# RG-LRU convolution from TensorE to GpSimd, with four reorderings, in a hybrid RG-LRU and mLSTM block

## The edit

- The RG-LRU convolution (RC) leaves TensorE and ScalarE. VectorE copies the projection from PSUM to a float32 tile (`rx32`), and GpSimd computes four multiplies and three additions in float32 for each half. ScalarE makes the bf16 copy for the gates (new step RU). The diagonal matrices `dgR` go.
- GA: ScalarE also copies the input gate out of the gates' bank, right behind the first exponential; VectorE then subtracts from that copy.
- RA, the exponentials of the RG-LRU, goes behind the values (VV).
- In the merge the mLSTM side (GM, BM) comes ahead of the RG-LRU side (GR, BR).
- At the start the constants are loaded ahead of the input rows, the first tile's gate chain lies within its first period, and the next rows' squares come ahead of the rows before. The decay's product with the mask moves from step GD to GC. The squares of WO are written to `xs`.

```diff
 def period(t, h, prev, gaps):
+    if not prev:
+        yield ("GA", t, 0, 0)
     yield ("MX", t, h, 0)
...
-    yield ("MZ", t, h, 0)
     yield ("RC", t, h, 0)
+    yield ("MZ", t, h, 0)
+    yield ("RC", t, h, 1)
     yield ("MZ", t, h, 1)
-    yield ("RC", t, h, 1)
     yield ("SC", t, h, 0)
...
+    yield ("RU", t, h, 0)
     yield ("RG", t, h, 0)
     yield from gaps[2]
+    yield ("RU", t, h, 1)
     yield ("RG", t, h, 1)
     yield ("DR", t, h, 0)
-    yield ("RA", t, h, 0)
     yield ("KB", t, h, 0)
     yield ("VV", t, h, 0)
     yield from gaps[3]
     yield ("MO", t, h, 0)
     yield ("KB", t, h, 1)
     yield ("VV", t, h, 1)
+    yield ("RA", t, h, 0)
     yield from gaps[4]
...
 def steps(NT):
+    yield ("DM", -1, 3, 0)
+    yield ("DR", -1, 3, 0)
+    yield ("X1", 0, 0, 0)
     for s in range(NSUB):
-        yield ("X1", 0, 0, s)
+        if s < NSUB - 1:
+            yield ("X1", 0, 0, s + 1)
         yield ("X2", 0, 0, s)
         yield ("X3", 0, 0, s)
-    yield ("DM", -1, 3, 0)
-    yield ("DR", -1, 3, 0)
-    yield ("GA", 0, 0, 0)
...
         elif st == "GA":
-            groups.append((("gi", t), [(v_g, 8 * t + 3), (a_lf, 2 * t + 1)]))
+            groups.append((("gi", t), [(a_lf, 3 * t + 2)]))
...
 def tensor_program(eng):
-            elif st == "RC":
-                b = empty_bank("ru", n)
-                q.wait_ge(v_rxb, n + 1)
-                q.wait_ge(p_hiR, n + 1)
-                q.wait_ge(p_dgR, n + 1)
-                for jj in range(4):
-                    inst = mm(b, dgR[:, s, jj, :], rxb[:, s, jj:jj + T], jj == 0, jj == 3)
-                inst.then_inc(pe_ru, 1)
...
 def scalar_program(eng):
                 q.act(g_lf, bank(BANK["gi", t])[32:36, :], AF.Exp, bias=nbf[:, 0:1], scale=-1.0).then_inc(a_lf, 1)
-                q.wait_ge(a_lf, 2 * t + 1)
+                q.act(g_A, bank(BANK["gi", t])[0:4, :], AF.Identity, bias=bif[:, 0:1]).then_inc(a_lf, 1)
+                q.wait_ge(a_lf, 3 * t + 1)
                 q.act(g_lf, g_lf, AF.Ln, bias=1.0).then_inc(a_lf, 1)
...
-            elif st == "RC":
-                q.wait_ge(pe_ru, n + 1)
+            elif st == "RU":
+                q.wait_ge(p_u, 7 * n + 7)
                 q.wait_ge(pe_rg, 2 * (n - 1))
-                q.act(ubf[:, s, :], bank(BANK["ru", n]), AF.Identity, bias=pv[:, PV_RCB, c:c + 1]).then_inc(a_u, 1)
-                q.wait_ge(v_b, n - 1)
-                q.act(u32[:, s, :], bank(BANK["ru", n]), AF.Identity, bias=pv[:, PV_RCB, c:c + 1]).then_inc(a_u, 1)
+                q.act(ubf[:, s, :], u32[:, s, :], AF.Copy).then_inc(a_u, 1)
...
 def vector_program(eng):
-                q.wait_ge(pe_if, t + 1)
-                q.stt(g_A, bank(BANK["gi", t])[0:4, :], bif[:, 0:1], g_B, ALU.add, ALU.subtract).then_inc(v_g, 1)
+                q.tt(g_A, g_A, g_B, ALU.subtract).then_inc(v_g, 1)
...
                 q.wait_ge(pe_rx, n + 1)
+                q.wait_ge(p_u, 7 * (n - 2) + 7)
                 q.wait_ge(p_hoR, n - 1)
-                q.cp(rxb[:, s, 3:3 + T], bank(BANK["rx", n])).then_inc(v_rxb, 1)
+                q.cp(rx32[:, s, 3:3 + T], bank(BANK["rx", n])).then_inc(v_rx, 1)
...
 def gpsimd_program(eng):
+            elif st == "RC":
+                n = 2 * g + s
+                c = 2 * i + s
+                q.wait_ge(v_rx, n + 1)
+                q.wait_ge(p_hiR, n + 1)
+                q.wait_ge(v_b, n - 1)
+                q.ts(u32[:, s, :], rx32[:, s, 3:3 + T], pv[:, PV_RCW + 3, c:c + 1], pv[:, PV_RCB, c:c + 1],
+                     ALU.mult, ALU.add).then_inc(p_u, 1)
+                for jj in range(3):
+                    q.wait_ge(p_u, 7 * n + 1 + 2 * jj)
+                    q.ts(tap[:], rx32[:, s, jj:jj + T], pv[:, PV_RCW + jj, c:c + 1], 0.0,
+                         ALU.mult, ALU.add).then_inc(p_u, 1)
+                    q.wait_ge(p_u, 7 * n + 2 + 2 * jj)
+                    q.tt(u32[:, s, :], u32[:, s, :], tap[:], ALU.add).then_inc(p_u, 1)
```

More of the change, by code:

```diff
@@ L106, in gap_steps @@
     if h < 3 and t > 0:
-        merge = [(k, t - 1, d, 0) for d in range(KC) for k in ("GR", "GM", "BR", "BM")]
+        merge = [(k, t - 1, d, 0) for d in range(KC) for k in ("GM", "GR", "BM", "BR")]
         share = merge[11 * h:11 * h + 11]
@@ L149, in period @@
         yield ("EH", *prev, 0)
+    if not prev:
+        yield ("GB", t, 0, 0)
     yield ("RX", t, h, 0)
+    if not prev:
+        yield ("GB", t, 1, 0)
     yield ("RX", t, h, 1)
+    if not prev:
+        yield ("GB", t, 2, 0)
     if prev:
@@ L160, in period @@
         yield ("ET", *prev, 0)
+    if not prev:
+        yield ("GC", t, 0, 0)
+    yield ("RC", t, h, 0)
     yield ("MZ", t, h, 0)
-    yield ("RC", t, h, 0)
+    yield ("RC", t, h, 1)
     yield ("MZ", t, h, 1)
-    yield ("RC", t, h, 1)
     yield ("SC", t, h, 0)
     yield from gaps[0]
+    if not prev:
+        yield ("GD", t, 0, 0)
+        yield ("GE", t, 0, 0)
     yield ("QK", t, h, 0)
@@ L222, in steps @@
     yield ("E0", *prev, 0)
-    yield ("GR", p, 0, 0)
+    yield ("GM", p, 0, 0)
     yield ("E1", *prev, 0)
@@ L229, in steps @@
     yield ("RY", *prev, 0)
+    yield ("ET", *prev, 0)
     yield ("RZ", *prev, 1)
     yield ("RY", *prev, 1)
-    yield ("ET", *prev, 0)
-    yield ("GM", p, 0, 0)
+    yield ("GR", p, 0, 0)
+    yield ("BM", p, 0, 0)
     yield ("BR", p, 0, 0)
-    yield ("BM", p, 0, 0)
     for d in range(1, KC):
-        for k in ("GR", "GM", "BR", "BM"):
+        for k in ("GM", "GR", "BM", "BR"):
             yield (k, p, d, 0)
@@ L276, in build @@
     xs = sb("xs", [128, D], BF16)
-    junk = sb("junk", [128, T], BF16)
+    tap = sb("tap", [128, T])
     xnT = sb("xnT", [128, 3, KC, T], BF16)
@@ L299, in build @@
     wif = sb("wif", [128, 8, 36], BF16)
-    dgR = sb("dgR", [128, 2, 4, 128], BF16)
     dgM = sb("dgM", [128, 2, 4, 128], BF16)
-    rxb = sb("rxb", [128, 2, 3 + T], BF16)
+    rx32 = sb("rx32", [128, 2, 3 + T])
     mxb = sb("mxb", [128, 2, 3 + T], BF16)
-    hisR = sb("hisR", [128, KC, 3], BF16)
+    hisR = sb("hisR", [128, KC, 3])
     hisM = sb("hisM", [128, KC, 3], BF16)
@@ L380, in build @@
     st_out = [sem("st_out0"), sem("st_out1")]
-    pe_xT, pe_if, pe_gt, pe_rx, pe_ru, pe_rg, pe_rz = [
-        sem(n) for n in ("pe_xT", "pe_if", "pe_gt", "pe_rx", "pe_ru", "pe_rg", "pe_rz")]
+    pe_xT, pe_if, pe_gt, pe_rx, pe_rg, pe_rz = [
+        sem(n) for n in ("pe_xT", "pe_if", "pe_gt", "pe_rx", "pe_rg", "pe_rz")]
     pe_mx, pe_mc, pe_mz, pe_q, pe_qw, pe_kb, pe_vv, pe_mo = [
@@ L392, in build @@
         sem(n) for n in ("a_c", "a_cb", "a_mz", "a_q", "a_v", "a_to", "a_C", "a_hn", "a_tf", "a_ss2")]
-    v_set, v_ms, v_xnT, v_gst, v_g, v_gx, v_rh, v_wt, v_rxb, v_u, v_b, v_hs, v_hh, v_yr = [
-        sem(n) for n in ("v_set", "v_ms", "v_xnT", "v_gst", "v_g", "v_gx", "v_rh", "v_wt", "v_rxb", "v_u", "v_b",
+    v_set, v_ms, v_xnT, v_gst, v_g, v_gx, v_rh, v_wt, v_rx, v_u, v_b, v_hs, v_hh, v_yr = [
+        sem(n) for n in ("v_set", "v_ms", "v_xnT", "v_gst", "v_g", "v_gx", "v_rh", "v_wt", "v_rx", "v_u", "v_b",
                          "v_hs", "v_hh", "v_yr")]
@@ L400, in build @@
     v_y1, v_y2, v_yT, v_m2, v_ob = [sem(n) for n in ("v_y1", "v_y2", "v_yT", "v_m2", "v_ob")]
-    p_set, p_rstd, p_dgR, p_hoR, p_hiR, p_dgM, p_hoM, p_hiM, p_c0, p_h0, p_scm, p_rs, p_rs2, p_out = [
-        sem(n) for n in ("p_set", "p_rstd", "p_dgR", "p_hoR", "p_hiR", "p_dgM", "p_hoM", "p_hiM", "p_c0", "p_h0",
+    p_set, p_rstd, p_u, p_hoR, p_hiR, p_dgM, p_hoM, p_hiM, p_c0, p_h0, p_scm, p_rs, p_rs2, p_out = [
+        sem(n) for n in ("p_set", "p_rstd", "p_u", "p_hoR", "p_hiR", "p_dgM", "p_hoM", "p_hiM", "p_c0", "p_h0",
                          "p_scm", "p_rs", "p_rs2", "p_out")]
@@ L439, in build @@
         elif st == "RX":
-            groups.append((("rx", n), [(v_rxb, n + 1)]))
-        elif st == "RC":
-            groups.append((("ru", n), [(a_u, 2 * n + 2)]))
+            groups.append((("rx", n), [(v_rx, n + 1)]))
         elif st == "RG":
@@ L448, in build @@
         elif st == "GR":
-            groups.append((("gr", t, i), [(a_tf, 16 * t + 2 * i + 1)]))
+            groups.append((("gr", t, i), [(a_tf, 16 * t + 2 * i + 2)]))
         elif st == "GM":
-            groups.append((("gm", t, i), [(a_tf, 16 * t + 2 * i + 2)]))
+            groups.append((("gm", t, i), [(a_tf, 16 * t + 2 * i + 1)]))
         elif st == "BR":
-            groups.append((("br", t, i), [(v_y1, 8 * t + i + 1)]))
+            groups.append((("br", t, i), [(v_y2, 8 * t + i + 1)]))
         elif st == "BM":
-            groups.append((("bm", t, i), [(v_y2, 8 * t + i + 1)]))
+            groups.append((("bm", t, i), [(v_y1, 8 * t + i + 1)]))
         elif st == "WO":
@@ L708, in tensor_program @@
                 q.wait_ge(ld_wx, 16)
-                q.wait_ge(a_u, 2 * n + 2)
+                q.wait_ge(a_u, n + 1)
                 c = 2 * i + s
@@ L752, in scalar_program @@
                 q.wait_ge(a_ss, k)
-                q.wait_ge(pe_xT, k)
```

(56 more changed lines are left out.)

## What the kernel has to compute

```python
xn = rms_norm(x, g_pre)                       # x: (16, 2048, 1024) float32
r_x, r_z, m_x, m_z, m_o, m_i, m_f, gate_r, gate_m = split(xn @ w_in)

u = causal_dwconv(r_x, rg_conv_w, rg_conv_b)  # 4 taps for each channel
r = sigmoid(headwise(u, rg_w_a) + rg_b_a)
i = sigmoid(headwise(u, rg_w_x) + rg_b_x)
log_a = -8.0 * r * softplus(-rg_lambda)
h_r = scan(h = exp(log_a) * h + sqrt(-expm1(2 * log_a)) * (i * u))
y_r = h_r * silu(r_z)

c = silu(causal_dwconv(m_x, ml_conv_w, ml_conv_b))
q, k, v = heads(c @ w_q), heads(c @ w_k) / 16, heads(m_x @ w_v)   # headwise, 4 heads of 256
i_pre, logf = m_i + ml_b_i, log_sigmoid(m_f + ml_b_f)
h_m = mlstm_chunkwise(q, k, v, i_pre, logf)   # chunks of 128
h_m = groupnorm(sigmoid(m_o) * h_m) * ml_norm_g + ml_skip * c
y_m = h_m * silu(m_z)

y = sigmoid(gate_r) * (y_r @ w_branch_r) + sigmoid(gate_m) * (y_m @ w_branch_m)
out = x + rms_norm(y @ w_out, g_post)
```

## The kernel as it stood

| | before |
|---|---|
| time, median of 3 runs | 1822.35 us |
| time of the profiled execution | 1822.02 us |
| its span, slowest core | 1820.2 us |
| spans of the 8 cores | 1802.9 to 1820.2 us |
| granted TensorE clock, slowest core | 0.947 of full |
| TensorE busy | 1565.1 us, 86% |
| VectorE busy | 1059.0 us, 58% |
| ScalarE busy | 1033.7 us, 57% |
| GpSimd busy | 484.6 us, 27% |
| chain of waits: TensorE, VectorE, ScalarE, GpSimd | 50%, 22%, 12%, 2% |

### Profiler output for the unedited kernel

How to read it: one execution, slowest core, us unless ns; L and a number is a source line. 1 busy time by engine, 2 the same in 40 slices (tenths; PEclk the granted TensorE clock), 3 DMA queues, 4 the chain that set the end, 5 groups by cost and what they waited for, 6 DMA issues and landing times.

```text
span 1820.2 us, 27777 instructions; the slowest of 8 cores (1802.9 to 1820.2 us)
## 1 busy us (share of the span) xinstructions
PE 1565.1 (86%) x8800; PEld 816.1 (45%) x8800; DVE 1059.0 (58%) x2356; ACT 1033.7 (57%) x1715; POOL 484.6 (27%) x1066
## 2 busy tenths in 40 slices
PE   1878789988899889998899978998899979999795
PEld 0444444444454444544454444544445544454442
DVE  2366546665556666666566565566656665566633
ACT  2566556654666645666566645765456664556511
POOL 5343323332122130222322222221312223211202
PEclk9788799998999999998999989998999998999898
DMA  9765467756443273433644255442644337332654
GB/s 179 172 138 134 100 125 177 187 148 200 154 139 122 82 240 102 145 93 116 220 134 133 96 164 164 122 125 73 232 133 133 102 97 225 104 118 75 213 169 139
DMA packets 130632, 260.52 MB, mean 143 GB/s; under 512 B 16312, under 2 KB 16696, under 8 KB 130488
## 3 DMA queue, kind: packets, MB, share of 16 engines
q1 hardware_dynamic: 115784, 235.65, 40.8%
q0 software_dynamic: 14704, 23.09, 8.7%
HBM read 244.02 MB, written 37.75 MB: 155 GB/s over the span
## 4 chain that ended last, share of the span: by engine, by line
PE 50%; DVE 22%; ACT 12%; issue 8%; DMA 4%; POOL 2%; SPq 1%; DVEq 0%; POOLq 0%; ACTq 0%
PE ps L551 49%; DVE s_hh L77 4%; ACT L63 3%; DVE s_a2s L66 2%; ACT s_a2s L63 2%; DVE s_scm L74 2%; DVE s_Cst L74 2%; DMA s_ring<-wbf 2%; DMA wbf<-s_ring 2%; DVE s_ymT L66 1%; DVE s_trm L74 1%; DVE s_to_ L74 1%; ACT s_wva L63 1%; DVE s_hh L74 1%; ACT s_ti L63 1%
## 5 line engine op out<-in xcount | busy, mean ns | idle before, releaser
L551 PE MATMUL ps<-s_xnT,s_ring 128*128 128x512 bf16 x3072 | 708.8, 382 | 17.1 <-ACT s_wva L63 9.7
L551 PEld LDWEIGHTS ps<-s_xnT,s_ring 128*128 128x128 bf16 x3072 | 299.8, 98 | 366.2 <-issue 36.2
L63 ACT ACTIVATE s_trm<-ps 128x512 f32<-128x512 f32 x128 | 76.6, 598 | 180.5 <-PE ps L551 180.4
L63 ACT ACT_TABLE_LOAD x105 | 134.7, 1283 | 63.0 <-PE ps L551 60.5
L551 PE MATMUL ps<-s_ring,s_yT 128*128 128x512 bf16 x512 | 135.7, 424 | 23.1 <-DMA s_ring<-wbf 21.4
L66 POOL TENSOR_TENSOR s_rs<-s_epsv,s_neghalf 128x4 f32<-128x4 f32 x32 | 32.6, 1019 | 458.4 <-DVE s_epsv L74 450.6
L551 PE MATMUL ps<-s_yrT,s_ring 128*128 128x512 bf16 x512 | 123.6, 385 | 21.6 <-DVE s_yrT L74 17.1
L551 PE MATMUL ps<-s_ring,s_xnT 128*128 128x256 bf16 x1024 | 130.6, 284 | 0.8 <-ACT s_wva L63 0.7
L74 DVE SCALAR_TENSOR_TENSOR s_hh<-ps,s_hh 128x512 f32<-128x512 f32 x64 | 44.1, 689 | 144.6 <-ACT s_tz L63 144.5
L63 ACT ACTIVATE s_hn<-s_to_,s_nmr,s_rs 128x256 bf16<-128x256 f32 x128 | 66.2, 588 | 105.3 <-DVE s_nmr L74 105.3
L551 PE MATMUL ps<-s_ymT,s_ring 128*128 128x512 bf16 x512 | 120.9, 379 | 3.8 <-DVE s_scm L74 2.1
(11 more groups left out here) (138 smaller groups left out, 2661.7 us busy)
## 6 DMA issues: line engine op xcount, KB each, us to landing
s_ring<-wbf SPq DMA_DIRECT2D x624, 256.0 KB, 3.1
s_xt<-x SPq DMA_DIRECT2D x63, 512.0 KB, 4.5
s_ring<-wbig POOLq DMA_DIRECT2D x80, 256.0 KB, 6.4
wbf<-s_ring SPq DMA_DIRECT2D x80, 256.0 KB, 6.3
out<-s_xt SPq DMA_DIRECT2D x32, 512.0 KB, 5.6
s_yT<-wqkv POOLq DMA_DIRECT2D x2, 512.0 KB, 27.5
s_obuf<-x SPq DMA_DIRECT2D x1, 512.0 KB, 20.4
s_wv<-wqkv POOLq DMA_DIRECT2D x1, 512.0 KB, 39.9
```

Source lines behind the costliest of these rows:

```text
L63: return self.on(self.eng.activation(out, in_, func, **kw))
L551: return q.on(eng.matmul(out, lhsT, rhs, start=start, stop=stop))
```

## Forecast, written ahead of the run

The prediction took TensorE, busy for 86% of the span, to bound the kernel. From 1822.02 us, about 140 us removed less about 30 us given back led to a forecast of 1712 us, range 1670 to 1790.

## Timing with the edit

The edit cost 9.5% of the run time.

The kernel became slower: ratio of its runs to those of the kernel before 1.095, 95% interval 1.0925 to 1.0978. Runs in which the cores of one die were granted a lower clock, such as one of the four here (2110.07 us), are not part of any ratio in this text.

The account below looks back on a forecast made before the run.

Parts of the forecast that it names:

- 65.8 us of TensorE: RG-LRU convolution: its 256 matmuls, all on TensorE's path, were to go and save 65.8 us.
- 30 us given back: GpSimd's queue behind the convolution, its competition with VectorE, and first-tile weight-load waits were to cost about 30 us.
- The first half arrives in time and the second just so.: GpSimd's convolution halves against TensorE's about 14 us from first RG-LRU eviction to gate matmuls; 12.6 us a head.
- The three waits that the reorderings free: TensorE's waits: gates' bank 42 us, values about 20 us, first tile's gate chain about 12 us less.
- The strongest case against: GpSimd takes 20 us a head beside busy VectorE; TensorE waits 5 us in 32 heads, 160 us; near 1850 us.

## Afterwards

### Why the prediction was wrong

It forecast 1712 us and 6% faster; the kernel is 9.5% slower. Nearly all of the miss of 285 us lies in the convolution, which was to save 36 us (65.8 us of TensorE less 30 us given back) and cost 253 us.

**The main cause.** TensorE waits 267.4 us for the convolution's bf16 copy, where it waited 0.2 us before, and runs at a lower clock behind the long ones (granted 0.50 behind a wait of 10 us). With the convolution alone put back on TensorE and the rest of the change kept, the kernel took 1744.0 us, not 1997.3 us: the move to GpSimd costs 253 us. Nearly half of it is a queue. The power that makes the next tile's norm factor, 0.55 us on GpSimd, stood behind the convolution; ScalarE waited for it (139.0 us in 15 waits, 125 us of them in 14 heads), and the copy that TensorE needs stood behind that step on ScalarE. With only the norm's first step (squares, mean and power) moved ahead of the convolution the kernel took 1879.8 us, 117.5 us less. The rest hangs on the convolution's length and on the copies' place: with two of the four taps left out as well, and both copies moved forward, the waits for the copies fell to 20.4 us and the kernel took 1720.9 us.

**The step that failed.** The prediction allowed about 30 us for all that follows from GpSimd's queue, its competition with VectorE and the weights' waits. It named the norm factors, but only as work in that sum; as a wait of ScalarE, and of what stands behind in ScalarE's order, that one item measured 117.5 us, and all that follows from the convolution on GpSimd far more: TensorE waits 267.4 us for the copies. TensorE's waits for weights, in the same 30 us, grew by only 4 us (21.4 to 25.6 us).

**"The first half arrives in time and the second just so."** The first was right by its own chain: in a head read from the trace it was ready 12.4 us after the end of the first eviction, and TensorE came to its gate matmul 14.9 us after it, where about 14 us were forecast. That helped nothing, because the copy could not be issued. The second half was late once the queue was mended: with the norm's step moved ahead TensorE waited about 3 us for it in most heads. GpSimd needed 16.4 us a head where 12.6 us were forecast: its additions took 1.26 us alone and 1.44 us on average, its multiplies 0.69 and 0.97 us on average. It also started 2.4 us after the eviction had ended, since u's buffer waited for VectorE's product of the head before; this wait the prediction did not see.

**The copy's place on ScalarE.** It was not priced at all. With two taps left out, so that u was early, TensorE still waited 119 us in 57 pieces, 25 of them of 1.36 us, for a copy that stands directly behind an eviction. Moving the first copy forward with the whole convolution made the kernel 20 us slower, since ScalarE then stood waiting for GpSimd. Leaving out two taps alone, which also shortens the queue, took 201.6 us off. So with the whole convolution the copy's place alone could not be mended.

**65.8 us of TensorE work removed.** The matmuls went, the time did not: busy time was 1565.1 us before and 1568.2 us after. The term was too large to begin with. 65.8 us is the busy time of these 256 matmuls by themselves, and their records (379 ns long, 0.22 us apart) overlap those of their neighbours; without them TensorE's busy time in the kernel before would be 49.9 us less (added up from the trace). What was left was lost to the clock. Against the kernel with the convolution alone back on TensorE (1554.0 us) the changed one has some 50 us less to do and is busy for 14.2 us more, 64 us in all; it spends 242.5 us of its busy time at a granted clock of 0.50, and the other 112.8 us. Since 16 matmuls at 1.00 took the time of 8 at 0.50 (3.61 and 3.62 us), half of that difference, 65 us, is the clock's. The prediction gave the waits no price beyond their length. Even with two taps left out and both orders mended, the kernel came only 23 us below the one that keeps these matmuls.

**The three waits that the reorderings free.** 42 + 20 + 12 = 74 us were forecast, and with the convolution kept on TensorE they and the smaller parts of the change bring 4.0%, 73 us (62 to 85 us by the interval). The waits for the gates' bank (50.1 us) and for the values (36.1 us) have no line in the trace after, so the mechanism was right. That the sums agree so closely is partly luck: more went than was forecast, and some came back. With the convolution on TensorE the wait for the mLSTM's state (`s_Cst`) rose from 9.1 to 28.3 us and that for the product with the RG-LRU's output (`s_hh`) from 4.2 to 26.9 us. The shares of the three were not measured one by one.

**The strongest case against.** It gave GpSimd 20 us a head and TensorE 5 us of waiting in each of 32, ending near 1850 us (its terms give 1822 - 140 + 160 = 1842 us, and 1872 us with the 30 us given back). The waiting came, with 8.4 us a head on average; the case held neither the queue nor the clock, and the kernel went past it.

### What to carry to other kernels

Before work goes to an engine with spare time, list what else passes through its queue and who waits for it: here a 0.55 us step that became ready halfway through 16 us of convolution became a 9 us wait of another engine, and that engine's order handed it on to work that was ready. In a program with one order of steps for all engines, short steps that others wait for go ahead of the long one, and the length that counts is from start to the consumer, not the busy share (GpSimd was busy for 46% of the span). Price matmuls that are to go by what TensorE's busy time is without them (49.9 us here, not 65.8), and price a new wait with the slow matmuls behind it: here the clock took back more than the matmuls had cost.

### What the runs showed of the hardware

- GpSimd and VectorE slow each other on float32 tiles of 128x512 in SBUF, and which of them loses differs from one overlap to the next. In one head of the changed kernel GpSimd's addition took 1.26 us while VectorE was idle, and 2.05 us where it began within VectorE's scan, which took 1.46 us in place of 1.28 us. VectorE's product of two SBUF tiles (`s_ymT`), begun 0.13 us after another addition, took 1.69 us in place of 0.69 us, while that addition still took 1.26 us. GpSimd's multiply took 0.69 us alone and up to 1.76 us beside VectorE. On average the product took 1.16 us, where it takes 0.69 us with the convolution on TensorE; VectorE's step with one of its inputs in PSUM (`s_scm`) kept its 0.75 us. The Trainium skill's "GPSIMD Engine Reference" (Key points) says that the two share SBUF interfaces and names VectorE instructions with two SBUF inputs as one case; the trace agrees, and gives the sizes.
- Equal waits need not cost the same. Two kernels, which differ in the place of one copy, waited 171 and 175 us for the same copies, in 64 and in 43 pieces; the second had a granted clock of 0.914 against 0.930, 227.6 against 190.2 us of TensorE's busy time at 0.50, and was 20 us slower. That the fewer, longer pieces are the reason is likely, and not isolated.
- The busy time of a group of matmuls is not what its removal saves. 256 matmuls with 65.8 us of busy time by themselves were 49.9 us of TensorE's busy time, the rest being covered by the records of their neighbours.
